# One weight difference of a Strassen-like feed-forward product, read from SBUF alone instead of from a PSUM copy

### What does this kernel compute?

```python
def _swiglu(x, w_gate, w_up, w_down):
    return (jax.nn.silu(x @ w_gate) * (x @ w_up)) @ w_down

x = _layer_norm(ALPHA * x + mix, ln1_g[layer], ln1_b[layer])
x = _layer_norm(ALPHA * x + _swiglu(x, ffn_w_gate[layer], ffn_w_up[layer], ffn_w_down[layer]),
                ln2_g[layer], ln2_b[layer])
```

### What does the change do?

`S3` reads `W11` where it landed in SBUF. ScalarE no longer copies `W11` to PSUM, and the bank that held the copy is left unused during the seven-product stretch. `S1`, `S2` and `S4` read the copy of `W22` as before. VectorE now waits for ScalarE's copy ahead of `S1` alone, and for the landing of `W11` ahead of `S3`.

```diff
@@ into_ffn (ScalarE)
-                for which in range(2):
-                    stage(b1, which)
+                stage(b1, 1)
...
-                for which in range(2):
-                    stage(b1 + 1, which)
+                stage(b1 + 1, 1)
@@ ffn (ScalarE)
-                        if n in (3, 4) and not last_pair:
-                            stage(b + 2, n - 3)
-                        if n in (9, 10) and not last_pair:
-                            stage(b + 3, n - 9)
+                        if n == 4 and not last_pair:
+                            stage(b + 2, 1)
+                        if n == 10 and not last_pair:
+                            stage(b + 3, 1)
@@ weight_sums (VectorE)
                     if name in ("S1", "S3"):
-                        dve.wait_ge(s["staged"], 2 * nth_block(b) + 1 + (name == "S1"))
                         landed(dve, b, "W21")
-                        dve.tensor_tensor(sum_of(b, name), staging_bank(b, int(name == "S1")), in_raw(b, "W21"),
+                        if name == "S1":
+                            dve.wait_ge(s["staged"], nth_block(b) + 1)
+                        else:
+                            landed(dve, b, "W11")
+                        one = staging_bank(b, 1) if name == "S1" else in_raw(b, "W11")
+                        dve.tensor_tensor(sum_of(b, name), one, in_raw(b, "W21"),
                                           ALU.add if name == "S1" else ALU.subtract).then_inc(s["sums"], 1)
```

### What does the profiler show before the change?

One profiled execution on the slowest core, in us unless ns is written; L12 is line 12 of the kernel. 1 busy time (PEld: TensorE's weight loads), 2 busy tenths in 40 slices (PEclk: granted clock), 3 DMA queues, 4 the chain that ended last, 5 costly groups with the idle time before them and its releaser, 6 DMA issues. The chain is left out here.

```text
span 1215.0 us, 22182 instructions
## 1 busy us (share of the span) xinstructions
PE 1196.6 (98%) x8532; PEld 1054.1 (87%) x8532; DVE 734.7 (60%) x1204; ACT 643.2 (53%) x1098; POOL 691.8 (57%) x404
## 2 busy tenths in 40 slices
PE   9999999999999999999999999999999999999997
PEld 7877887999999978887777888888799999997885
DVE  5556628866666692027678855554975656579105
ACT  4166825777777741225544356552577676773211
POOL 4243344866666597535744347464486666669641
PEclk9999999999999999999999999999999999999999
DMA  7332051433333124332244243123243333323331
GB/s 248 109 139 71 2 171 55 123 105 105 105 105 105 58 100 156 104 104 72 84 124 120 75 134 97 27 71 104 71 130 104 106 104 107 88 79 103 123 104 69
DMA packets 148971, 123.29 MB, mean 101 GB/s; under 512 B 20866, under 2 KB 123460, under 8 KB 148868
## 3 DMA queue, kind: packets, MB, share of 16 engines
q1 hardware_dynamic: 141124, 118.57, 31.8%
q10 hardware_dynamic: 7744, 3.32, 1.1%
HBM read 117.93 MB, written 3.70 MB: 100 GB/s over the span
## 5 line engine op out<-in xcount | busy, mean ns | idle before, releaser
L859 POOL TENSOR_TENSOR w_lo<-w_raw,w_hi 128x1024 fp32r<-128x1024 f32 (+1 forms) x120 | 285.5, 2399 | 288.4 <-ACT w_hi L1024 263.9
L1024 ACT ACTIVATE w_hi<-w_raw 128x1024 fp32r<-128x1024 f32 (+1 forms) x120 | 116.6, 1022 | 192.3 <-issue 98.9
L943 POOL TENSOR_TENSOR w_lo<-w_raw,w_hi 128x512 fp32r<-128x512 f32 x120 | 160.9, 1344 | 72.4 <-ACT w_hi L1052 69.1
L2357 PE MATMUL bank<-x_hi,w_hi 128*128 128x256 f32 x640 | 181.5, 284 | 2.2 <-DVE x_lo L1622 1.2
L2358 PE MATMUL bank<-x_lo,w_hi 128*128 128x256 f32 x640 | 181.1, 283 | 0.0
L2359 PE MATMUL bank<-x_hi,w_lo 128*128 128x256 f32 x640 | 181.1, 283 | 0.0
L2133 PE MATMUL bank<-w_hi,x_hi 128*128 128x512 f32 (+1 forms) x380 | 148.0, 389 | 2.0 <-ACT g_v L1266 1.4
L2134 PE MATMUL bank<-w_lo,x_hi 128*128 128x512 f32 (+1 forms) x380 | 144.7, 381 | 0.0
L943 POOL TENSOR_TENSOR w_lo<-w_sum,w_hi 128x512 fp32r<-128x512 f32 x80 | 113.0, 1423 | 50.5 <-ACT w_hi L1052 50.5
L2135 PE MATMUL bank<-w_hi,h_lo 128*128 128x512 f32 x352 | 137.0, 389 | 0.0
L2357 PE MATMUL bank<-xt_hi,w_hi 128*128 128x256 f32 x480 | 136.2, 284 | 0.2
(11 more groups left out here) (356 smaller groups left out, 2716.6 us busy)
## 6 DMA issues: line engine op xcount, KB each, us to landing
w_raw<-ffn_w_gate_dram SPq DMA_DIRECT2D x80, 256.0 KB, 3.7
w_raw<-ffn_w_up_dram SPq DMA_DIRECT2D x80, 256.0 KB, 3.0
w_raw<-ffn_w_down_dram SPq DMA_DIRECT2D x20, 1024.0 KB, 5.1
w_raw<-od_w_in_dram SPq DMA_DIRECT2D x16, 1024.0 KB, 5.6
w_raw<-ev_w_in_dram SPq DMA_DIRECT2D x8, 1024.0 KB, 6.2
w_raw<-ev_w_out_dram SPq DMA_DIRECT2D x4, 1024.0 KB, 5.1
w_raw<-od_w_out_dram SPq DMA_DIRECT2D x4, 1024.0 KB, 5.0
x_fm<-x_fm_dram SPq DMA_DIRECT2D x8, 256.0 KB, 6.6
```

The source lines that it names most:

```text
L859: pool.tensor_tensor(w_lo[:, w_slot(b), c], w_raw[:, b % 2, c], w_hi[:, w_slot(b), c].bitcast(F32), ALU.subtract).then_inc(w_lo_ready, 1)
L943: pool.tensor_tensor(lo, operand_in(layer, o), hi.bitcast(F32), ALU.subtract).then_inc(s["op_lo_pool"], 1)
L1024: act.activation(w_hi[:, w_slot(i), c], w_raw[:, i % 2, c], ACT.Copy).then_inc(w_hi_ready, 1)
L2357: pe.matmul(ps, w[0], x[0], start=start, stop=False, skip_group_check=True)
```

### How long did it take before?

| | |
|---|---|
| time, median of 3 runs | 1217.99 us (1216.79 to 1218.07) |
| profiled execution, its own time | 1217.0 us |
| span of the profile | 1215.0 us |
| TensorE (PE) busy | 1196.6 us, 98% |
| VectorE (DVE) busy | 734.7 us, 60% |
| ScalarE (ACT) busy | 643.2 us, 53% |
| GpSimd (POOL) busy | 691.8 us, 57% |

### What was expected?

The prediction took TensorE to bound the kernel, credited the removed copies with nothing, and put collisions at 0.9 to 1.7 us, partly borne by GpSimd. It forecast 1.0 us more: 1219.0 us, range 1217.0 to 1221.2.

### Did it help?

Change in run time: +0.19%.

| | before | after |
|---|---|---|
| median of 17 runs each | 1217.48 us (1216.79 to 1218.26) | 1219.78 us (1218.99 to 1220.33) |
| ratio, 95% interval | | 1.0019 (1.0013 to 1.0026) |
| span of the profiled execution | 1215.0 us | 1217.9 us |
| ScalarE busy | 643.2 us | 623.5 us |
| GpSimd busy | 691.8 us | 700.6 us |

The account below looks back on a forecast made before the run.

Parts of the forecast that it names:

- TensorE bounds the steady stretch: Steady feed-forward, 250 to 430 us: TensorE busy 180.00 of 180.00 us, leaving no idle time to fill; collisions there are hidden.
- Differences that meet GpSimd grow by 0.43 us: Entry of each layer's feed-forward part: one or two collisions per layer, 0.9 to 1.7 us; GpSimd may bear part; forecast 1.0.
- TensorE pays through its wait for VectorE's later subtraction: At each layer's feed-forward entry, VectorE runs without a break and TensorE waits for its later subtraction, 1.2 us in two waits.
- The removed copies are worth nothing: Removing 40 ScalarE copies, some 23 us in all, gains nothing, since ScalarE has idle time where they run.
- The other side: Each collision doubles the difference and delays GpSimd's split; the steady stretch waits too, about 1222 us; chance of slower 0.14.

### Why the forecast of about 1 us more was right in direction and wrong in its terms

**The main cause.** The change makes the kernel 2.3 us slower (1217.48 to 1219.78 us, ratio 1.0019, 1.0013 to 1.0026) because VectorE's difference `S3 = W11 - W21`, once both operands lie in SBUF, waits for a GpSimd operation that is under way. This happens in the first three of each layer's 20 blocks, where it takes 1.18 to 1.53 us in the place of 0.69, and there VectorE has no slack. With GpSimd's operations beside the first and the third of them shortened, these two took 0.67 and 0.68 us, and the second, beside an operation left whole, stayed at 1.52. With the operand moved to SBUF and ScalarE's copies kept, the kernel took 1220.68 us; with the copies of `W11` removed and the difference reading the PSUM copy of `W22` in its place, 1216.65 us. So the SBUF operand costs 3.1 to 3.2 us (1219.78 less 1216.65, 1220.68 less 1217.45), and removing the copies gives back 0.8 to 0.9 us (1217.45 less 1216.65, 1220.68 less 1219.78).

- *TensorE bounds the steady stretch, and nothing there changes.* This held. After the change TensorE is busy for 175.00 of 175.00 us between 250 and 425 us, and both layers lose all their time before the 19th of the 140 seven-product-scheme products of a layer. With the copy of `W11` back in only the first three blocks of each layer, and 34 of 40 differences still from SBUF, the kernel took 1216.45 us.

- *Differences that meet GpSimd grow by 0.43 us, one or two in each layer, and the forecast let GpSimd bear part of it: 1.0 us in all.* The mechanism was right; this was the step that failed in size. Three differences of each layer wait for GpSimd, not one or two, and they grow by 0.50, 0.83 and 0.49 us (1186, 1525 and 1181 ns in layer 0, less 691), 1.8 us of VectorE's time in a layer. The ten pairs of column tiles took 204.80 us after the change, against 203.23 with the PSUM operand: 1.6 us more in a layer. That is a net figure, as other subtractions of VectorE met GpSimd at other moments (`x_lo` 1.10 us shorter; of the weights' low parts, `w_lo`, one 0.40 shorter and a later one 0.81 longer). The growth was taken from one row, the longest subtraction of that kind before, 1120 ns; but what a meeting costs follows what is left of the GpSimd operation under way. 0.63, 0.98 and 0.63 us were left at the start of the three, each some 0.14 us more than it grew. The trace of the kernel before holds all three meetings; there the same differences, with an operand in PSUM, took 0.68 us beside them (VectorE's three, then two of the GpSimd operations):

```profile
216.69 0.68 DVE L1588 TENSOR_TENSOR w_sum<-bank,w_raw 128x512 f32<-128x512 f32 x1
...
223.06 0.68 DVE L1588 TENSOR_TENSOR w_sum<-bank,w_raw 128x512 f32<-128x512 f32 x1
...
232.84 0.68 DVE L1588 TENSOR_TENSOR w_sum<-bank,w_raw 128x512 f32<-128x512 f32 x1
...
215.04 2.29 POOL L943 TENSOR_TENSOR w_lo<-w_raw,w_hi 128x512 fp32r<-128x512 f32 x1
...
231.67 1.81 POOL L943 TENSOR_TENSOR w_lo<-w_raw,w_hi 128x512 fp32r<-128x512 f32 x1
```

With the operation from 220.55 to 224.03 us beside the second, 0.64, 0.98 and 0.64 us of GpSimd's work were left at these starts, so number and size of the three could have been estimated ahead of the change. The Trainium skill, page "SBUF — State Buffer", states in its section "Who interferes with whom" that a VectorE instruction with two SBUF inputs contends with a GpSimd instruction that reads SBUF, and in its section "Summary: rules for kernel authors" that the second one to issue is blocked until the first finishes. The trace agrees, but for the last 0.15 us: the difference begun at 224.32 us ended 0.55 us behind the GpSimd operation that had begun at 221.81, while one begun 0.15 us before such an end took 0.70 us.

- *TensorE pays through its wait for VectorE's later subtraction, `x_lo`.* This step was wrong. That wait, 0.6 us in each layer before, vanished: the later VectorE met GpSimd at another moment, and the subtraction fell from 2310 to 1212 ns. TensorE's longer waits are in two other places: 0.5 us in each layer for ScalarE's copy of the first product, which stands in ScalarE's order behind the roundings and copies that wait for the late sums, and 1.0 us where it had waited 0.5, for VectorE's last product of the first pair (`h_raw`), behind the third block's long difference and the fourth block's sums. Three shorter holds, 0.2 to 0.3 us each, come on top; one of them ends 0.15 us behind a GpSimd operation that a difference had delayed, and what ends another, ahead of the 6th product, stays open.

- *The removed copies are worth nothing, as ScalarE has idle time.* This was wrong too, by 0.8 to 0.9 us. In the blocks behind the entry VectorE waits for ScalarE's copy of `W22`, and before the change that copy stood behind the copy of `W11`: ahead of the fourth block's sums VectorE idled 1.52 us before, 1.07 after, and 1.08 with the copies removed and the PSUM operand. The line before, and the line of that run:

```profile
240.26 1.29 DVE L1588 TENSOR_TENSOR w_sum<-bank,w_raw 128x512 f32<-128x512 f32 x2 [1.52 <-ACT bank L1039]
...
240.46 1.29 DVE L1588 TENSOR_TENSOR w_sum<-bank,w_raw 128x512 f32<-128x512 f32 x2 [1.08 <-ACT bank L1039]
```

With the copies of `W11` gone and no long difference, TensorE's ten pairs took 203.23 and 203.17 us in the two layers, against 203.64 and 203.62 before; the hold ahead of the 19th product, which waits for `h_raw`, fell from 0.77 to 0.34 us. For the time of this run alone the interval of the ratio (0.9985 to 1.0003) does not exclude zero; that both layers' stretches shrink alike, and that the two comparisons agree in size, is what the term rests on. They agree by different waits: beside the long differences, the removed copies shortened TensorE's waits for ScalarE's copies of products, from 1.9 to 1.0 us over the run.

- *The other side: doubled collisions, and the steady stretch begins to wait, 1222 us.* The three long differences of a layer grew to 1.7 to 2.2 times (0.69 to 1.18 and 1.53 us), and GpSimd's operations were delayed in their turn (1.74 and 1.80 us beside 1.30), but the steady stretch took them without a wait. Of its 34 differences 16 came 34 to 39 ns ahead of GpSimd, which then paid, and for the other 18 nobody did.

Where the forecast's terms came to about 1 us, the runs show 3.1 to 3.2 less 0.8 to 0.9. That 1219.78 us lies 0.8 us from the forecast of 1219.0 is in part luck: the two terms missed in opposite directions, and the kernel before measured 0.5 us less over 17 runs than over the three from which the forecast started. The range of 1217.0 to 1221.2 us was wide enough to hold the loss without the saving too (1220.68 us).

### What carries over to other kernels?

In this kernel a copy of an operand in PSUM is worth its ScalarE time for one thing: it keeps VectorE clear of GpSimd. Before giving it up, list GpSimd's operations that will be under way at each start of the changed instruction, and price a meeting by what is left of the one that came first, not by a typical slow row. Look for the meetings where the ring of operands ahead of TensorE is being filled, and keep the PSUM operand there alone: with 6 of 40 copies kept, the rest of the change cost nothing (1216.45 us, ratio 0.9992, 0.9984 to 1.0001). A copy on an engine that is idle half the time can still stand ahead of a copy that someone waits for.

### What did the runs show of the hardware that was not expected?

Who comes first decides who pays, and by how little does not matter: 36 ns ahead, the difference takes 0.68 us and GpSimd 1.80; 0.98 us before GpSimd's end, the difference takes 1.53. A meeting at the very end of a GpSimd operation is free. The fourth block's difference after the change, and that GpSimd operation:

```profile
242.74 0.70 DVE L1590 TENSOR_TENSOR w_sum<-w_raw 128x512 f32<-128x512 f32 x1
...
241.59 1.30 POOL L943 TENSOR_TENSOR w_lo<-w_raw,w_hi 128x512 fp32r<-128x512 f32 x1 [0.82 <-ACT w_hi L1052]
```

The difference began 0.15 us before GpSimd's recorded end (242.89) and took 0.70 us. With 0.18 to 0.21 us left, in the kernel with the copies kept, such differences took 731 to 751 ns, and with 0.63 us left 1.18. All of them ended 0.55 us (545 to 554 ns) behind the recorded end of the GpSimd operation; alone, a difference takes 0.69 us from start to end.
